# Depthwise convolution on VectorE: one accumulator, each tap in two half-width instructions

**Profile.** One profiled execution on the slowest core, in us unless ns is written; L12 is line 12 of the kernel. 1 busy time (PEld: TensorE's weight loads), 2 busy tenths in 40 slices (PEclk: granted clock), 3 DMA queues, 4 the chain that ended last, 5 costly groups with the idle time before them and its releaser, 6 DMA issues.

```text
span 595.9 us, 10872 instructions
## 1 busy us (share of the span) xinstructions
PE 540.7 (91%) x4060; PEld 494.8 (83%) x4060; DVE 425.6 (71%) x837; ACT 305.3 (51%) x732; POOL 304.1 (51%) x281
## 2 busy tenths in 40 slices
PE   0899999999896799889999998899999999899992
PEld 0899999999856799888999997687778778579992
DVE  4889998999998967897578021756876877873144
ACT  6766265385476874655335325355445355537220
POOL 4778778898899750774629731101300301416034
PEclk9899999999999799999999999999999999999997
DMA  7423223223305310350224232030030040121003
GB/s 253 127 71 109 76 74 96 83 56 94 91 1 145 118 52 2 105 149 11 55 88 125 87 88 60 6 86 19 2 91 19 0 127 20 53 54 54 1 30 122
DMA packets 31397, 43.17 MB, mean 72 GB/s; under 512 B 5840, under 2 KB 21744, under 8 KB 31344
## 3 DMA queue, kind: packets, MB, share of 16 engines
q1 hardware_dynamic: 31344, 42.47, 24.3%
HBM read 37.25 MB, written 3.10 MB: 68 GB/s over the span
## 4 chain that ended last, share of the span: by engine, by line
PE 56%; DVE 22%; POOL 7%; issue 7%; ACT 4%; SPq 3%; DMA 2%; POOLq 0%; DVEq 0%; ACTq 0%
PE ps L462 14%; PE ps L464 13%; PE ps L463 13%; DVE ps L1029 8%; POOL part L1386 4%; PE ps L1754 4%; PE ps L1795 3%; PE ps L1775 3%; ACT probs L866 1%; DVE probs L1280 1%; POOL rtop_lo L453 1%; DVE ps L956 1%; POOL rlow_lo L453 1%; DVE rowmax L1253 1%; SPq L518 1%
## 5 line engine op out<-in xcount | busy, mean ns | idle before, releaser
L453 POOL TENSOR_TENSOR rlow_lo<-stage,rlow_hi 128x384 fp32r<-128x384 f32 (+2 forms) x88 | 97.8, 1128 | 194.8 <-ACT rlow_hi L447 194.7
L462 PE MATMUL ps<-act_hi,rlow_hi 128*128 128x272 f32 (+1 forms) x368 | 110.1, 299 | 14.1 <-issue 6.6
L1029 DVE SCALAR_TENSOR_TENSOR ps<-v,vecs,ps 128x574 f32<-128x574 f32 x162 | 118.3, 812 | 0.0
L462 PE MATMUL ps<-act_hi,rtop_hi 128*128 128x272 f32 x384 | 111.9, 291 | 3.0 <-DVE v L1000 1.7
L464 PE MATMUL ps<-act_hi,rtop_lo 128*128 128x272 f32 x384 | 111.1, 289 | 0.0
L463 PE MATMUL ps<-act_lo,rtop_hi 128*128 128x272 f32 x384 | 110.5, 288 | 0.0
L464 PE MATMUL ps<-act_hi,rlow_lo 128*128 128x272 f32 (+1 forms) x368 | 108.3, 294 | 0.0
L463 PE MATMUL ps<-act_lo,rlow_hi 128*128 128x272 f32 (+1 forms) x368 | 108.2, 294 | 0.0
L462 PEld LDWEIGHTS ps<-act_hi,rlow_hi 128*128 128x128 f32 (+1 forms) x368 | 70.7, 192 | 16.4 <-issue 8.8
L462 PEld LDWEIGHTS ps<-act_hi,rtop_hi 128*128 128x128 f32 x384 | 72.2, 188 | 4.0 <-POOL rtop_lo L453 2.0
L453 POOL TENSOR_TENSOR rtop_lo<-stage,rtop_hi 128x384 fp32r<-128x384 f32 (+1 forms) x56 | 64.1, 1169 | 22.1 <-ACT rtop_hi L447 22.1
(11 more groups left out here) (191 smaller groups left out, 1223.6 us busy)
## 6 DMA issues: line engine op xcount, KB each, us to landing
stage<-w_in SPq DMA_DIRECT2D x64, 192.0 KB, 2.6
stage<-w_bi SPq DMA_DIRECT2D x24, 256.0 KB, 2.7
stage<-w_ao SPq DMA_DIRECT2D x16, 256.0 KB, 3.1
stage<-w_bo SPq DMA_DIRECT2D x16, 256.0 KB, 2.7
stage<-w_qb SPq DMA_DIRECT2D x16, 192.0 KB, 2.6
xT<-x_t SPq DMA_DIRECT2D x4, 544.0 KB, 5.4
y_out<-xT SPq DMA_DIRECT2D x16, 136.0 KB, 1.8
stage<-w_kb SPq DMA_DIRECT2D x8, 256.0 KB, 2.6
```

Source lines behind the costliest of these rows:

```text
L453: nc.gpsimd.tensor_tensor(l, stage[:, u % STAGES, 0:unit_cols(u)], h.bitcast(F32), ALU.subtract).then_inc(lo_done, 1)
L462: nc.tensor.matmul(out, wh, xh, start=start, stop=False)
L1029: ins = nc.vector.scalar_tensor_tensor(out=dst, in0=src, scalar=tap, in1=dst, op0=ALU.mult, op1=ALU.add)
```

**Starting point.**

| what | value |
|---|---|
| median of 3 timed runs | 596.04 us (595.51 to 597.89) |
| span of the profiled execution | 595.9 us |
| TensorE busy | 540.7 us (91%) |
| VectorE busy | 425.6 us (71%) |
| ScalarE busy | 305.3 us (51%) |
| GpSimd busy | 304.1 us (51%) |
| taps on VectorE that multiply and add (L1029) | 162 instructions, 118.3 us |
| share of the chain that ended last | TensorE 56%, VectorE 22%, GpSimd 7% |

**Task.**

```python
def conv_module(u, buf, w_in, w_dw, b_dw, g_ln, b_ln, w_out):
    a, gl, z = jnp.split(u @ w_in, 3, axis=-1)          # D = 1024 -> 3 x 1024
    v = a * jax.nn.sigmoid(gl)
    vp = jnp.concatenate([buf.astype(v.dtype), v], axis=1)
    y = lax.conv_general_dilated(vp, w_dw[:, None, :].astype(vp.dtype), window_strides=(1,),
                                 padding='VALID', dimension_numbers=('NWC', 'WIO', 'NWC'),
                                 feature_group_count=CONV_CH) + b_dw     # 31 taps per channel
    y = jax.nn.silu(layernorm(y, g_ln, b_ln))
    out = (y * jax.nn.silu(z)) @ w_out
    return out, vp[:, vp.shape[1] - (CONV_WIDTH - 1):]
```

**Patch.** There is one accumulator in place of two. Each tap is done in two instructions, one on columns 0 to 286 and one on columns 287 to 573, and each instruction waits until the one before the last is done, which is the same half of the tap before. Tap 0 writes the accumulator with the bias, and every further tap multiplies and adds (tap 1 was a plain multiplication before). The addition of the second accumulator to `part` at the end of a tile is gone.

```diff
+CHALF = CCOLS // 2
...
-        acc = [flat[:, 4 * 512 + CCOLS * i:4 * 512 + CCOLS * i + CCOLS] for i in range(2)]
+        acc = flat[:, 4 * 512:4 * 512 + CCOLS]
...
                 for w in range(taps):
                     if not last and w == taps - GLU_AHEAD[j]:
                         glu(j + 1)
-                    dst = acc[w % 2]
-                    src = v[:, j % 2, w:w + CCOLS]
                     tap = vecs[:, V_DW + WIDTH * j + w:V_DW + WIDTH * j + w + 1]
-                    if w == 0:
-                        ins = nc.vector.tensor_scalar(dst, src, tap, vecs[:, V_BDW + j:V_BDW + j + 1], ALU.mult, ALU.add)
-                    elif w == 1:
-                        ins = nc.vector.tensor_scalar(dst, src, tap, None, ALU.mult)
-                    else:
-                        dve.wait_ge(tap_done, taps_issued - 1)
-                        ins = nc.vector.scalar_tensor_tensor(out=dst, in0=src, scalar=tap, in1=dst,
-                                                             op0=ALU.mult, op1=ALU.add)
-                    ins.then_inc(tap_done, 1)
-                    taps_issued += 1
+                    for c in range(0, CCOLS, CHALF):
+                        dst = acc[:, c:c + CHALF]
+                        src = v[:, j % 2, w + c:w + c + CHALF]
+                        if w == 0:
+                            ins = nc.vector.tensor_scalar(dst, src, tap, vecs[:, V_BDW + j:V_BDW + j + 1], ALU.mult, ALU.add)
+                        else:
+                            dve.wait_ge(tap_done, taps_issued - 1)
+                            ins = nc.vector.scalar_tensor_tensor(out=dst, in0=src, scalar=tap, in1=dst,
+                                                                 op0=ALU.mult, op1=ALU.add)
+                        ins.then_inc(tap_done, 1)
+                        taps_issued += 1
...
                 rest = part[:, j % 2, :]
-                finish((rest[:, 0:SEQ], rest[:, SEQ + HIST:CCOLS]), acc[1], rest).then_inc(tap_done, 1)
-                taps_issued += 1
-                dve.wait_ge(tap_done, taps_issued)
                 outs = (rest[:, 0:SEQ], rest[:, SEQ + HIST:CCOLS]) if last else (y[:, j, 0:SEQ], y[:, j, SEQ:T])
-                ins = finish(outs, acc[0], rest)
+                ins = finish(outs, acc, rest)
```

**Forecast.** VectorE was taken to bound the convolution: 23 us for split taps less 6.6 us of removed additions, net 16.4 us, less 1.4 us taken up by its rest, makes 596 + 15 = 611 us, range 604 to 617.

**After the run.** Run time went up by 2.8%.

The changed kernel takes 613.58 us (median of 4 runs, 612.37 to 613.81) against 595.98 us before (595.51 to 597.89): a ratio of 1.0278, 95% interval 1.026 to 1.0297. It is slower by 17.6 us. The profiled spans differ by less, 611.8 - 595.9 = 15.9 us, because the profiled execution before lay high among its repeats (later runs of it spanned 593.7 to 596.4 us); one execution of the last experiment, at 1347.5 us, is left out of its ratio.

A forecast was written before the change was run, and what follows sets the result against it.

The forecast's parts named there:

- What bounds: Convolution: VectorE, busy 19.77 of 19.97 us per tile, bounds it; its gain or loss per tile moves the end.
- The price of a start: Convolution taps: 0.12 to 0.15 us fixed per start, 22 to 27 us over 178 taps, 23 taken.
- The wait on the instruction before the last: Half taps: costs nothing, as that half began 0.85 us earlier and takes 0.51 us.
- The rests: VectorE's long rest of 2.9 us, waiting for GpSimd's part: takes up perhaps half of itself, 1.4 us.
- Behind the convolution: After the convolution's end: nothing there gives the added time back, which makes 596 + 15 = 611 us.
- The strongest way to the other side: Taps: fixed part hidden, halves 0.36 us apart, removed additions bring about 590 us; chance of faster 0.07.

The follow-up runs named there:

- the last experiment: Kernel before with the first tap on ScalarE through PSUM and the odd tap first, both together: 595.57 us, ratio 0.9992.

**Why the prediction was right.**

The prediction was slower by 15 us, 611 us in a range of 604 to 617; measured were 613.58 us, slower by 17.6 us.

The main cause: VectorE had only 3.2 us of rests in the whole convolution, and the change gives it 178 more tap instructions, each of which costs 0.125 us beyond its columns. A pair of halves takes 0.847 us from start to start, where one full tap took 0.72 us. That is 7 x 3.06 us for the tiles of 24 taps and 1.3 us for the last tile's 10, 22.7 us more, less 8 x 0.83 = 6.6 us for the removed additions.

- **What bounds.** The prediction said that VectorE bounds the convolution and that its work moves the end one to one. With three taps per tile left out of the changed kernel, 15.2 of the 17.8 us removed came back (598.37 us), and with a third instruction per tap the time rose by 21.8 us (635.4 us), where 178 x 0.125 = 22.3 were to be expected. It holds, up to where VectorE meets GpSimd and TensorE again. The prediction called TensorE nearly as full; in the tile that it read TensorE was the fuller one (19.97 of 19.97 us). What speaks for VectorE there are the waits: behind that tile's start VectorE had no rest up to the end of the convolution, while TensorE waited 2.8 us for v.
- **The price of a start.** It took 0.12 to 0.15 us from a similar operation of 272 columns in the trace before and used 23 us in all; 22.7 us were measured. With taps cut into 512 and 62 columns the kernel took 613.15 us, so the place of the cut, tried at two, makes no difference. With halves but two accumulators and both final additions it took 618.26 us, and the halves still started 0.424 us apart, so the sharing of one accumulator is not what costs. The Trainium skill ("Vector Engine (DVE) Microarchitecture Reference", section 5.2 on measured stream behaviour) gives 1.0417 ns a column and about 75 ns an instruction after overlap. The trace agrees on the column (1.04 ns between 62 and 512 columns), not on the fixed part of these taps: that is 0.125 us with a per-partition scalar, and 0.363 - 287 x 0.00104 = 0.064 us with a constant.
- **The wait on the instruction before the last.** It was said to cost nothing. With two accumulators, where a half waits for the fourth instruction before it, starts stayed at 0.424 us: right.
- **The rests.** It let VectorE's rest of 2.9 us take up half of itself, 1.4 us. All of it was taken up: the rests before (2.5 us for GpSimd's part and 0.7 us before values v) are gone, 3.2 us.
- **Behind the convolution.** It said that nothing there gives the loss back, which held, but it had no term for what adds to it. As VectorE got slower, TensorE waited longer for the next v (9.6 us in four waits, in place of 2.8 in two) and for the last tile's y (3.2 us in place of 1.6). After the longer ones, two of 3.9 us and the one of 3.2, its granted clock fell (0.52 for 5 us after one of them, where the kernel before had 1.00 throughout this stage). VectorE then waited 1.3 us before the last values v, and 1.7 us longer than before for the layer norm's sums. With extra products in TensorE's idle time the clock stayed at 1.00, the first of these waits shrank to 0.3 us and the second to its length before, and the kernel took 609.84 us, 3.7 us less (3.0 by the ratios to the kernel before).
- **The sum.** 22.7 - 6.6 - 3.2 + 1.3 + 1.7 = 15.9 us. In the two profiles the way from the first values v to the reciprocal behind the layer norm's sums grew by (207.11 - 33.06) - (191.64 - 33.32) = 15.7 us, and the whole spans by 15.9. The medians differ by 17.6 us; the other 1.7 us lie outside this sum, which goes by the two profiles. That the forecast came so close is in part luck: it gave the rests 1.8 us too little and left out the two waits that grew, 3.0 us, and the two errors nearly cancel.

The strongest way to the other side, halves 0.36 us apart and 590 us, did not come: with a weight per channel they start 0.424 us apart. With a constant weight in place of the per-channel one they do start 0.363 us apart (593.36 us), but not because the fixed part is hidden: 0.064 us of it is left.

The change's idea has a cost of its own even without the split: one accumulator at full width, each tap waiting for the last, took 611.75 us, 0.856 us a tap. Two accumulators avoid that wait for 0.83 us of additions per tile, while 24 taps would pay 3 us for it.

**What to carry to other kernels.**

On an engine without idle time, count instruction starts and the waits on the instruction just before: here a start cost 0.125 us and an exposed wait 0.13 us a tap, so a second accumulator, paid once per 24 taps, is cheaper than either. What can still be had is in the order at the seams: doing the odd tap first, so that final additions and the next tile's first tap don't wait for the last write, took 593.82 us against 596.04 (ratio 0.9964, 0.9953 to 0.9975). And look at the engine that the slower one feeds: its longer waits may cost clock and come back as waits elsewhere, here about 3 us. Work moved off VectorE brings no gain here where it makes the next engine late: with the first tap on ScalarE, through PSUM, VectorE's work fell by 3.7 us and its waits grew by 2.8, and the kernel took 596.65 us.

**What the runs showed of the hardware that was not expected.**

- A per-partition scalar made the start of these VectorE instructions dearer: 287 columns started 0.424 us apart with it and 0.363 us with a constant, all else the same.
- Taps of 574 columns that each waited for the instruction directly before them started 0.856 us apart; with two accumulators, where each waited only for the second instruction before it, they started 0.72 us apart.
- A VectorE instruction with two SBUF inputs took 0.82 us where GpSimd was idle at its start (three tiles) and 1.08 to 1.75 us where GpSimd was at work (five tiles); with one of the inputs in PSUM a row of 16 taps took 11.66 us, as in the kernel before. The Trainium skill ("GPSIMD Engine Reference", section 1, Specifications) says that GpSimd's SBUF interfaces are shared with VectorE, with contention for instructions with two SBUF inputs. The trace agrees: in one of these tiles the tap of 574 columns took 1.52 us, 0.7 us longer.
- TensorE's granted clock fell from 2.4 to 1.2 GHz after it had waited 3.9 us for its input, and a product then took 0.23 us in place of 0.12.
